# Windowed attention: the probabilities are normalized on ScalarE, and VectorE's gate product and first rotation step move between mask and reciprocal

### Which function is being tuned?

```python
s = jnp.einsum('bnqhgd,bnkhd->bnhgqk', qb, kb) * (HEAD_DIM ** -0.5)
s = jnp.where(valid[None, :, None, None], s, -jnp.inf)      # |i-j| <= 128
m = jnp.maximum(jnp.max(s, axis=-1, keepdims=True), sk)     # sk: the head's sink
p = jnp.exp(s - m)
denom = jnp.sum(p, axis=-1, keepdims=True) + jnp.exp(sk - m)
o = jnp.einsum('bnhgqk,bnkhd->bnqhgd', p / denom, vb)
...
attn = o * jax.nn.silu(g_attn)
```

### What does the change do?

ScalarE multiplies the probabilities by the reciprocal denominator, right after each exponential and ahead of the copy to pt_hi. VectorE keeps the reciprocal. In step 2 its gate product, and in step 6 the first part of the rotation, come between the mask and the reciprocal instead of after pt_lo; the last head of the second group has no rotation.

```diff
+            def normalize(m, n):
+
+                c0 = (3 - len(key_blocks(n))) * P
+                act.wait_ge(rdenom_done, m + n + 1)
+                nc.scalar.activation(probs[:, n % 2, c0:3 * P], probs[:, n % 2, c0:3 * P], ACT.Identity,
+                                     scale=rdenom[:, 0:1]).then_inc(probs_ready, 1)
+
...
                     if n < NB:
                         exponentials(m, n)
+                        normalize(m, n)
...
                     if n == NB + 2 and more:
                         exponentials(m + NB, 0)
+                        normalize(m + NB, 0)
...
                 exponentials(g * HEADS * NB, 0)
+                normalize(g * HEADS * NB, 0)
...
-            def normalize(m, n):
-                c0 = (3 - len(key_blocks(n))) * P
+            def denominators(m, n):
                 dve.wait_ge(exp_done, m + n + 2)
                 dve.wait_ge(probs_ready, m + n + 1)
                 nc.vector.reciprocal(rdenom[:, :], denom[:, :]).then_inc(rdenom_done, 1)
-                dve.wait_ge(rdenom_done, m + n + 1)
-                nc.vector.tensor_scalar(probs[:, n % 2, c0:3 * P], probs[:, n % 2, c0:3 * P],
-                                        rdenom[:, 0:1], None, ALU.mult).then_inc(probs_ready, 1)
...
                         mask_scores(m, n)
-                        normalize(m, n)
+                        if n == 2:
+                            silu(g, h)
+                        if n == NB - 2 and not first_conv:
+                            rope(0, *turn)
+                        denominators(m, n)
...
-                    if n == 2:
-                        silu(g, h)
-                    if NB - 2 <= n <= NB and not first_conv:
+                    if NB - 2 < n <= NB and not first_conv:
                         rope(n - NB + 2, *turn)
...
                         if more:
-                            normalize(m + NB, 0)
+                            denominators(m + NB, 0)
```

More of the change, by code:

```diff
@@ L1700, in _ @@
                 mask_scores(g * HEADS * NB, 0)
-                normalize(g * HEADS * NB, 0)
+                denominators(g * HEADS * NB, 0)
                 with dve.Fori(0, HEADS - 1) as h:
```

### Where does the old version spend its time?

The page is one execution under the profiler, slowest core; times in us unless marked ns, Lnnn a source line. Parts: engine busy times, 40 slices in busy tenths (PEclk is TensorE's granted clock), DMA queues, the critical chain, the costliest instruction groups (busy, mean ns, idle before and its releaser), DMA issues. The chain is left out here.

```text
span 1064.0 us, 12973 instructions
## 1 busy us (share of the span) xinstructions
PE 1022.1 (96%) x4642; PEld 837.8 (79%) x4642; DVE 738.0 (69%) x845; ACT 442.0 (42%) x630; POOL 616.9 (58%) x374
## 2 busy tenths in 40 slices
PE   8999999999999999999979999999999999899996
PEld 6888788888877888887867888878888778688885
DVE  4867777304778774657896878868788586848755
ACT  3133333212343344583746584665846741002022
POOL 3662524455343333534379999999999735365323
PEclk9999999999999999999989999999999999999999
DMA  8353231476232121315334434344343685937012
GB/s 319 108 169 119 99 119 63 155 256 198 99 118 97 61 79 50 130 69 190 117 109 138 148 100 139 100 139 140 100 145 91 236 303 211 378 107 297 1 53 107
DMA packets 63541, 150.50 MB, mean 141 GB/s; under 512 B 6784, under 2 KB 7168, under 8 KB 63360
## 3 DMA queue, kind: packets, MB, share of 16 engines
q1 hardware_dynamic: 54848, 127.69, 35.8%
q10 hardware_dynamic: 8640, 22.11, 5.3%
HBM read 108.88 MB, written 40.89 MB: 141 GB/s over the span
## 5 line engine op out<-in xcount | busy, mean ns | idle before, releaser
L681 POOL TENSOR_SCALAR w_hi<-raw 128x1024 fp32r<-128x1024 f32 (+1 forms) x46 | 60.1, 1307 | 283.4 <-PE proj L817 225.1
L817 PE MATMUL proj<-xt_hi,w_hi 128*128 128x512 f32 x480 | 194.9, 406 | 3.6 <-DVE stage_out L1511 1.2
L819 PE MATMUL proj<-xt_hi,w_lo 128*128 128x512 f32 x480 | 188.4, 393 | 0.0
L818 PE MATMUL proj<-xt_lo,w_hi 128*128 128x512 f32 x480 | 188.4, 393 | 0.0
L716 POOL TENSOR_TENSOR w_lo<-raw,w_hi 128x512 fp32r<-128x512 f32 x66 | 130.1, 1974 | 11.6 <-ACT w_hi L1150 7.2
L684 POOL TENSOR_TENSOR w_lo<-raw,w_hi 128x1024 fp32r<-128x1024 f32 (+1 forms) x46 | 122.4, 2660 | 3.8
L817 PEld LDWEIGHTS proj<-xt_hi,w_hi 128*128 128x128 f32 x480 | 90.6, 189 | 21.1 <-issue 2.3
L819 PEld LDWEIGHTS proj<-xt_hi,w_lo 128*128 128x128 f32 x480 | 90.5, 189 | 20.1
L818 PEld LDWEIGHTS proj<-xt_lo,w_hi 128*128 128x128 f32 x480 | 90.8, 189 | 14.2
L1192 ACT ACTIVATE probs<-masked,neg_max 128x385 f32<-128x385 f32 (+1 forms) x64 | 38.0, 593 | 140.5 <-DVE neg_max L1586 140.5
L1004 PE MATMUL proj<-xt_hi,w_hi 128*128 128x512 f32 x224 | 88.9, 397 | 6.4 <-POOL w_lo L716 4.7
(11 more groups left out here) (195 smaller groups left out, 2470.8 us busy)
## 6 DMA issues: line engine op xcount, KB each, us to landing
raw<-stream SPq DMA_DIRECT2D x52, 512.0 KB, 4.4
presum_a<-stream SPq DMA_DIRECT2D x42, 256.0 KB, 2.8
sums<-presum_a SPq DMA_DIRECT2D x42, 256.0 KB, 2.0
raw<-sums SPq DMA_DIRECT2D x38, 256.0 KB, 2.6
spill<-part ACTq DMA_DIRECT2D x16, 512.0 KB, 2.8
merges<-stage_out ACTq DMA_DIRECT2D x32, 256.0 KB, 3.0
raw<-stream SPq DMA_DIRECT2D x31, 256.0 KB, 2.6
raw_half<-stream SPq DMA_DIRECT2D x21, 256.0 KB, 2.8
```

The source lines that it names most:

```text
L681: nc.gpsimd.tensor_scalar(hi, raw[:, raw_slot, cols], 1.0, 0.0, ALU.mult, ALU.add)\
L817: begun = nc.tensor.matmul(bank, wh, mov_hi, start=first, stop=False)
L818: nc.tensor.matmul(bank, wh, mov_lo, start=False, stop=False)
L819: return begun, nc.tensor.matmul(bank, wl, mov_hi, start=False, stop=last)
```

### What were the times without the change?

| | |
|---|---|
| Time, median of 3 | 1066.14 us (1065.84 to 1066.38) |
| The profiled execution: its own time, its span | 1065.85 us, 1064.0 us |
| TensorE matmuls busy | 1022.1 us, 96% of the span |
| VectorE, ScalarE, GpSimd busy | 738.0, 442.0, 616.9 us |
| Normalizing multiply on VectorE (L1597) | 64 times, 55.0 us, mean 859 ns, median 421, longest 2504 |
| Weight loads of the transposes wait for probs | 12.0 us in 16 waits |
| Transposes wait for pt_lo | 7.3 us in 14 waits |
| Weight loads of the scores wait for q_lo | 4.9 us in 6 waits |
| Reciprocal waits for the exponentials | 46.5 us in 58 waits |

### Faster or slower?

The edit cost 0.96% of the run time.

The changed kernel took 1077.22 us (median of 4, 1075.29 to 1078.26) against 1066.26 before (median of 4): 11.0 us slower by the medians, which is 1.03%. The ratio over all executions is 1.0096 (95% interval 1.0084 to 1.0108). The profiled execution took 1077.56 us, its span 1075.8 us.

What follows compares the result with a forecast made beforehand. The prediction took TensorE to set the pace in attention, busy 264.21 of 276.00 us. New waits of 14 us minus 10 us won made about 4 us slower than 1066.26: 1070 us, range 1062 to 1077.

Steps and rivals of the forecast that it cites:

- the direction: Whole kernel: slower, with a chance of 0.58, against 0.20 for the same and 0.22 for faster.
- the chain through the gate product: Step 2: late gate evacuation, tanh_g near 133.9, gate product, reciprocal near 135.2, multiply, pt_hi, then pt_lo at about 136.7.
- a wait of 1.8 us in every head: TensorE's transposes that need step 2's pt_lo, started at 134.87 without a wait before: about 1.8 us per head, 14 over eight.
- the delay of the gate evacuation: ScalarE, step 2: the evacuation moves back by 0.9 us, so tanh_g ends near 133.9 instead of 133.0.
- the sum: Attention heads: 14 us of new waits minus 10 us won, about 4 us slower, expected to reach the kernel's end.
- the gain: VectorE's multiply and the first rotation step that delayed step 7's mask go: 1.2 us per head, about 10 in all.
- The long multiplies: VectorE's multiply, one cause of TensorE's waits: 2.35 us in step 6 of this head, against 0.42 in quiet steps.
- The prediction's strongest case for a faster kernel: The step-2 chain costs only half, as TensorE's neighbouring waits vanish into it, while the 10 us are won: 1063 us.

### Why the prediction had the direction and the chain right, and the size wrong

**The main cause.** The changed kernel is 11.0 us slower because TensorE stands still for about 2.1 us ahead of the transposes of step 3, in six of the eight heads (0.31 and 1.01 us in the first head of each group, where the gate product waits 0 and 0.38 us for its input), and because its granted clock then falls to 0.50, 1.2 GHz, for 3.41 us in four of them. The wait is the end of one chain: ScalarE's multiply of step 1 and the pt_hi copy (the high part of the transposed block) behind it, the two activations that evacuate the gate, VectorE's gate product, the reciprocal, the multiply, pt_hi, and the low part pt_lo, for which the transposes wait. A second path is nearly as long: the exponential of step 2, too, stands behind the two gate activations. In the third head the reciprocal began 1.29 us after the start of that exponential, and 0.75 after it when the product was moved to step 3. So the product accounts for 0.54 of the 2.07 us, and the late exponential with what follows it for the other 1.53. Measured by the starts of the same matmuls, the waits cost 13.5 us over the heads, the lower clock 5.9, and everything else in the heads won 7.9 back.

**What each half of the change does.** With the multiply on ScalarE alone the kernel took 1073.65 us (ratio to before 1.0064), with the reordering on VectorE alone 1066.05 (0.9985), with both 1077.22 (1.0096). With the whole change kept and only the gate product moved from step 2 to step 3, it took 1067.42 (1.0000); with the whole change kept and only the gate evacuation put ahead of the exponential of step 1, 1065.34 (0.9988). The multiply alone already makes waits of 1.5 us, 8.7 us over the heads, because on ScalarE it pushes the gate evacuation into the way of the next exponential. The product ahead of the reciprocal lengthens each by another 0.54 to 0.73, and in the traces the clock falls only at that length. With the evacuation put ahead, the multiply and the product stay where the change put them: the waits are then 6.8 us in all, the 6.9 us won elsewhere in the heads pay for them, and the loss is gone.

**What the prediction had right.** It forecast 1070 us, with a range up to 1077; the kernel's 1077.22 lies at its very edge. It followed the chain through the gate product by rows of the kernel before and forecast a wait of 1.8 us in every head, 14 us in all. The waits were 2.06 to 2.26 us in six heads and less in two, 13.5 us by the matmuls; that the totals agree so closely is partly luck, as six waits were longer than forecast and two shorter. It put the delay of the gate evacuation at 0.9 us. In step 1 of the third head pt_hi began 0.62 us after the start of the exponential before (130.02 to 130.64) and 1.47 after the change (131.85 to 133.32), so the delay was 0.85: ScalarE stands idle for 0.23 us until the reciprocal is there, and its multiply of 384 columns takes 0.62, of which 0.53 pass before pt_hi begins. The rows before, then after:

```profile
130.02 0.62 ACT L1192 ACTIVATE probs<-masked,neg_max 128x385 f32<-128x385 f32 x1 [2.10 <-DVE neg_max L1586]
...
130.64 0.36 ACT L1150 ACTIVATE pt_hi<-aux 128x256 fp32r<-128x256 f32 x1
```

```profile
131.85 0.62 ACT L1192 ACTIVATE probs<-masked,neg_max 128x385 f32<-128x385 f32 x1 [1.50 <-DVE neg_max L1596]
...
133.32 0.37 ACT L1150 ACTIVATE pt_hi<-aux 128x256 fp32r<-128x256 f32 x1
```

**The step that failed: the sum had no term for TensorE's clock.** The prediction set 14 us of waits against 10 us won, 4 us slower. It treated a microsecond of waiting as a microsecond. By the starts of the matmuls the sum was 13.5 of waits and 5.9 of clock against 7.9 won, 11.5. Behind waits of 2.06 to 2.26 us the granted clock was 0.50 for 3.41 us in 8 of 12 cases, and each fall cost 1.26 to 1.57 us more. The 12 are six heads of the changed kernel and six of one with the product in step 3 and one more activation in the gate evacuation, which made the wait 2.10 us again. Behind the waits of 1.52 to 1.55 us, in six heads each with the multiply on ScalarE alone and with the product in step 3, it was 1.00 in all 12; each kernel was traced once. So moving the product by one step won 9.8 us by the medians (0.96% by the ratios) although it shortened each long wait by only 0.54 to 0.73: in the traces 4.8 us came from the waits and 5.9 from the clock. The kernel with the lengthened wait took 1076.75 us and had four falls. The Trainium skill, TensorE: Matmul & The Clock Gate, section "What's actually happening", has the array's clock at 1.2 or 2.4 GHz by how busy TensorE has lately been; the rows at 0.50 and 1.00 agree with the two levels.

**A term that was over-sized: the gain.** The prediction took 10 us of the 11.8 that TensorE was idle in the heads, for the multiply off VectorE and the earlier first rotation step. The heads won 7.9. The wait for pt_lo in step 7 went from 0.67 to 0.19 us, not to nothing, and the wait of about 0.6 us for a mask at the start of two heads stayed. By the starts of the matmuls 4.5 us were won in steps 7 and 8, and 3.2 from there to step 2 of the next head. With the reordering alone these were 0.3 and 4.8, so the first part needs the multiply on ScalarE and the second comes from the reordering. With the multiply on ScalarE but the rotation and the product in their old places, all else in the heads won only 1.4: 7.3 in steps 7 and 8 and 0.4 behind them went against 6.4 lost in steps 4 to 6. Whether the product's old place causes that loss was not shown.

**The long multiplies were real.** On VectorE the multiply took 2.35 us in step 6 of the third head; it began at 146.48, while GpSimd worked from 146.21 to 148.61 on w_lo (the low part of a weight), and ended 0.2 us behind it:

```profile
146.21 2.40 POOL L684 TENSOR_TENSOR w_lo<-raw,w_hi 128x1024 fp32r<-128x1024 f32 x1
```

With only the reordering, it again took 2.08 us beside such a GpSimd instruction. On ScalarE it takes 0.62 there, beside the same GpSimd instruction, and 0.62 on average over all 48 of this size. The Trainium skill, SBUF — State Buffer, section "Who interferes with whom", says that a VectorE tensor_scalar that works through both its ports and a GpSimd instruction exclude each other for a whole instruction, and that ScalarE waits for nobody; these rows agree with it, though they don't show whether VectorE stood still for the whole overlap.

**The other side.** The prediction's strongest case for a faster kernel, new waits at half their price (7 us) against the full 10 us won, had its first half come true where the gate evacuation was put ahead of the exponential of step 1: waits of 0.92 us, 6.8 us in all. But 6.9 were won against them and not 10, and the time was 1065.34 us and not 1063.

What stays open: why the clock fell in four of the six heads with nearly the same wait and not in the other two. The length of the wait doesn't tell these heads apart (2.06 us with a fall in the fourth head, 2.07 without one in the third), nor does the order of instructions on the engines, and no run was made on it.

### What carries over to other kernels?

When work moves from one engine to another, follow what stands behind it in the receiving engine's list: in the changed kernel the multiply had room in every step but the one in which an evacuation of about 2 us followed it, and an instruction put into an engine's idle time is free only if its own input is there by then. Price a new wait of TensorE with the granted clock in mind: here taking 4.8 us off the waits gave back 5.9 us of clock as well. And when two halves of a change touch the same step, try each by itself: here they gave +0.64% and -0.15%, and together +0.96%.

### What did the runs show of the hardware?

Waits of TensorE of 2.06 to 2.26 us, each after at least 34 us at full clock, were followed in 8 of 12 cases by 3.41 us at granted clock 0.50. The fall came from 0.22 us before the transposes began (at 99.92, transposes at 100.14) to 1.41 us after (at 352.50, transposes at 351.09). The prediction had put no price on so short an idle time.
